# Layer-norm variance, weight splits and token transposes moved to other engines and other places in two decoder blocks

**Profile.** The page is one execution under the profiler, slowest core; times in us unless marked ns, Lnnn a source line. Parts: engine busy times, 40 slices in busy tenths (PEclk is TensorE's granted clock), DMA queues, the critical chain, the costliest instruction groups (busy, mean ns, idle before and its releaser), DMA issues.

```text
span 1977.1 us, 29972 instructions
## 1 busy us (share of the span) xinstructions
PE 1963.2 (99%) x11718; PEld 1724.3 (87%) x11718; DVE 1365.5 (69%) x1681; ACT 1024.6 (52%) x1199; POOL 160.2 (8%) x148
## 2 busy tenths in 40 slices
PE   9999999999999999999999999999999999999998
PEld 8888999888888889988889979978888979978887
DVE  7666667666766666667666656577888566677887
ACT  6444555544454455565444553446555554355554
POOL 0000130000000003003002100040001301000000
PEclk9999999999999999999999999999999999999999
DMA  8554544555455555446554544564554544555552
GB/s 325 191 190 171 192 150 171 184 182 187 171 203 183 188 174 187 150 171 228 191 191 171 186 155 150 197 245 181 183 188 150 196 166 168 198 196 189 186 190 86
DMA packets 54693, 363.82 MB, mean 184 GB/s; under 512 B 6480, under 2 KB 7888, under 8 KB 11728
## 3 DMA queue, kind: packets, MB, share of 16 engines
q1 hardware_dynamic: 49680, 350.01, 49.4%
q0 software_dynamic: 1024, 7.34, 1.0%
q10 hardware_dynamic: 3904, 5.25, 0.9%
HBM read 357.33 MB, written 1.05 MB: 181 GB/s over the span
## 4 chain that ended last, share of the span: by engine, by line
PE 96%; DVE 2%; DMA 1%; ACT 1%; issue 1%; POOL 0%; POOLq 0%; SPq 0%; ACTq 0%; DVEq 0%
PE gate_two L1653 13%; PE up_two L1653 12%; PE bank L1583 9%; PE bank L1585 9%; PE bank L1584 9%; PE gate_two L1583 8%; PE gate_two L1585 8%; PE gate_two L1584 8%; PE gate_two L1655 6%; PE up_two L1655 6%; DMA raw<-stream 1%; PE bank L1769 1%; PE up_two L1800 1%; PE up_two L1784 1%; PE bank L2047 1%
## 5 line engine op out<-in xcount | busy, mean ns | idle before, releaser
L988 DVE TENSOR_TENSOR w_lo<-raw,w_hi 128x2048 fp32r<-128x2048 f32 x313 | 721.3, 2306 | 260.3 <-ACT w_hi L558 260.1
L558 ACT ACTIVATE w_hi<-raw 128x2048 fp32r<-128x2048 f32 x320 | 610.3, 1908 | 81.1 <-PE bank L1585 61.4
L1653 PE MATMUL gate_two<-br_parts,w_hi 128*128 128x512 f32 x1056 | 376.4, 399 | 0.6 <-DVE w_lo L1175 0.5
L1653 PE MATMUL up_two<-br_parts,w_hi 128*128 128x512 f32 x1024 | 364.2, 398 | 0.0
L1655 PE MATMUL gate_two<-br_parts,w_lo 128*128 128x256 f32 x1056 | 296.2, 281 | 0.0
L1655 PE MATMUL up_two<-br_parts,w_lo 128*128 128x256 f32 x1024 | 287.4, 281 | 0.0
L1583 PE MATMUL gate_two<-br_parts,w_hi 128*128 128x256 f32 x928 | 266.4, 287 | 0.0
L1584 PE MATMUL gate_two<-br_parts,w_lo 128*128 128x256 f32 x928 | 262.5, 283 | 0.0
L1585 PE MATMUL gate_two<-br_parts,w_hi 128*128 128x256 f32 x928 | 262.4, 283 | 0.0
L1653 PEld LDWEIGHTS gate_two<-br_parts,w_hi 128*128 128x128 f32 x1056 | 198.4, 188 | 49.5 <-issue 1.4
L1653 PEld LDWEIGHTS up_two<-br_parts,w_hi 128*128 128x128 f32 x1024 | 192.4, 188 | 47.9
(11 more groups left out here) (281 smaller groups left out, 2971.8 us busy)
## 6 DMA issues: line engine op xcount, KB each, us to landing
raw<-stream SPq DMA_DIRECT2D x328, 1024.0 KB, 4.8
area<-rpb POOLq DMA_DIRECT2D x2, 1536.0 KB, 8.9
area<-rows POOLq DMA_DIRECT2D x3, 1024.0 KB, 5.1
raw<-stream SPq DMA_DIRECT2D x8, 256.0 KB, 7.4
softT<-area ACTq DMA_DIRECT2D x32, 64.0 KB, 4.6
konst<-consts SPq DMA_DIRECT2D x1, 1344.0 KB, 8.7
area<-xT ACTq DMA_DIRECT2D x4, 256.0 KB, 6.5
x<-x_rows SPq DMA_DIRECT2D x1, 1024.0 KB, 11.1
```

Of the source, the lines that this page charges most:

```text
L558: act.activation(w_hi[:, s, :], raw[:, s, :], ACT.Copy).then_inc(hi_ready[s], 1)
L988: dve.tensor_tensor(w_lo[:, s, :], raw[:, s, :], w_hi[:, s, :].bitcast(F32), ALU.subtract).then_inc(lo_ready[s], 1)
L1653: pe.matmul(pair[:, f, :, :], w_hi[:, s, at:at + P], parts[:, :, k, :], start=k == 0, stop=False, skip_group_check=True)
```

**Starting point.**

| | before |
|---|---|
| median of 3 runs | 1979.01 us (1978.53 to 1979.49) |
| profiled execution, its own time | 1979.01 us |
| its span in the profile | 1977.1 us |
| matmul engine (PE) busy | 1963.2 us, 99% |
| VectorE (DVE) busy | 1365.5 us, 69% |
| ScalarE (ACT) busy | 1024.6 us, 52% |
| GpSimd (POOL) busy | 160.2 us, 8% |
| granted clock of PE, mean | 0.998 |

**Computes.**

```python
def conv_glu_ffn(x, w_up, conv_w, conv_b, w_down):
    h = x @ w_up
    hp = jnp.pad(h, ((0, 0), (1, 1), (0, 0)))
    h = hp[:, :-2] * conv_w[0] + hp[:, 1:-1] * conv_w[1] + hp[:, 2:] * conv_w[2] + conv_b
    a, b = jnp.split(h, 2, axis=-1)
    return (jax.nn.gelu(a) * b) @ w_down
...
    for i in range(DEPTH):
        proj = x @ w_in[i]
        q_na, k_na, v_na, q_r, k_r, v_r, g_r, gate_a, gate_b = jnp.split(proj, IN_SPLITS, axis=-1)
        ya = neighbourhood_attention(...)
        yb = bidirectional_retention(...)
        merged = jax.nn.sigmoid(gate_a) * (ya @ w_branch_a[i]) + jax.nn.sigmoid(gate_b) * (yb @ w_branch_b[i])
        y = merged @ w_out[i]
        x = layer_norm(DEEPNORM_ALPHA * x + y, ln1_g[i], ln1_b[i])
        ffn = conv_glu_ffn(x, w_up[i], conv_w[i], conv_b[i], w_down[i])
        ple = jax.nn.sigmoid(x @ w_ple_gate[i]) * (p[i] @ w_ple_proj[i])
        x = layer_norm(DEEPNORM_ALPHA * x + ffn + ple, ln2_g[i], ln2_b[i])
    return x
```

**Modification.** The variance plus epsilon of both layer norms is made by ScalarE instead of VectorE. The rear half of chunk 38 gets its upper part from ScalarE and not from VectorE, and both its parts later, among the scaled tiles. The transposes of the second half of the tokens stand in the middle of chunk 37 instead of ahead of it. In the feed-forward walk the split of the next chunk stands at the end of a step instead of early in A and B, and the residual base is made ahead of that split. The remainder of the turned retention heads stands at the end of its step.

```diff
@@ -821,6 +821,10 @@
                 here = Place(1, layer)
                 cur = col2[:, layer, :]
                 split_hi(2, here.uses(2))
+
+                def variance(n, a):
+                    act.wait_ge(ln_moments.sem, here.at(ln_moments, TT * n + a + 1))
+                    act.activation(ms[:, a:a + 1], ln_mv[:, a, 1:2], ACT.Identity, bias=eps5).then_inc(ln_var.sem, 1)
 
                 def normed(n, a):
                     act.wait_ge(ln_offset.sem, here.at(ln_offset, TT * n + a + 1))
@@ -908,7 +912,9 @@
 
                         split_hi_part(36 % SLOTS, rear, here.uses(36) + 1).then_inc(rear_hi.sem, 1)
                     elif m == 35:
+                        variance(0, 0)
                         split_hi_part(m % SLOTS, front, here.uses(m) + 1).then_inc(half_hi.sem, 1)
+                        variance(0, 1)
                         normed(0, 0)
                         normed(0, 1)
                     elif m == 36:
@@ -916,8 +922,10 @@
                             act.activation(ple_tok[:, a, 0:2 * T], flat(banks[4 + a][:, :, :]), ACT.Copy
                                            ).then_inc(ple_kept.sem, 1)
                         scaled_upper(0, (0, 1))
+                        split_hi_part(35 % SLOTS, rear, here.uses(35) + 1).then_inc(hi_ready[35 % SLOTS], 1)
+                        scaled_upper(0, (2, 3))
                         split_hi_part(m % SLOTS, front, here.uses(m) + 1).then_inc(hi_ready[m % SLOTS], 1)
-                        scaled_upper(0, range(2, DT))
+                        scaled_upper(0, range(4, DT))
                     elif not 0 <= m - 18 < RET_HEADS:
                         split_after(here, m)
@@ -927,7 +935,6 @@
                         chunk_done(here, c, turn)
                     if kind == "A":
                         lower_half(up_gate, gate_two).then_inc(gate_part.sem, 1)
-                        split_after(here, c, turn)
                         act.wait_ge(gate_sum.sem, here.at(gate_sum, i + 1))
                         for a in range(2):
                             mid = cur[:, bass.ds(i * 2 + (C_TAP + FT + a), 1)]
@@ -961,15 +967,18 @@
                             hidden_upper(here, PAIRS - 1, att_hi)
                     if kind == "D" and c < CHUNKS[1] - 2:
                         hidden_upper(here, i + 1)
-                    if c == CHUNKS[1] - 2:
+                    if c == CHUNKS[1] - 3:
+                        pass
+                    elif c == CHUNKS[1] - 2:
 
                         if layer < DEPTH - 1:
                             chunk_done(here, c, turn)
                             split_after(here, c, turn)
-                    elif kind == "D" and not final:
+                    elif not final:
                         split_after(here, c, turn)
                 ffn_walk(act, MIX2, step)
                 for a in range(TT):
+                    variance(1, a)
                     normed(1, a)
                 if layer < DEPTH - 1:
                     scaled_upper(1, range(DT))
@@ -1308,8 +1317,6 @@
                 def moments(n, a):
                     dve.wait_ge(z_parts.sem, here.at(z_parts, HALVES * n + (2 * a + 2 if n else 3 + a)))
                     dve.bn_aggr(ln_mv[:, a, :], ln_part[:, a, :, :].rearrange("p h s -> p (h s)")).then_inc(ln_moments.sem, 1)
-                    dve.wait_ge(ln_moments.sem, here.at(ln_moments, TT * n + a + 1))
-                    dve.tensor_scalar(ms[:, a:a + 1], ln_mv[:, a, 1:2], LN_EPS, None, ALU.add).then_inc(ln_var.sem, 1)
 
                 def away(n, a):
@@ -1339,11 +1346,6 @@
 
                     return (dve.scalar_tensor_tensor(out=part, in0=part, scalar=ALPHA, in1=gain, op0=ALU.mult, op1=ALU.mult),
                             dve.scalar_tensor_tensor(out=extra, in0=bias, scalar=ALPHA, in1=extra, op0=ALU.mult, op1=ALU.add))
-
-                def turned_lower(h):
-                    dve.wait_ge(ret_hi.sem, here.at(ret_hi, h + 1))
-                    rest(in_lo[:, 2 * h:2 * h + 2, :], banks[6][:, :, :], in_hi[:, 2 * h:2 * h + 2, :]
-                         ).then_inc(ret_ready.sem, 1)
 
                 for m in range(MIX2):
                     if m in (33, 35):
@@ -1389,8 +1391,6 @@
                         dve.wait_ge(ret_mv.sem, here.at(ret_mv, h + 1))
                         dve.tensor_tensor(group[:, b, :, 10:11], group[:, b, :, 7:8], group[:, b, :, 8:9], ALU.add
                                           ).then_inc(ret_var.sem, 1)
-                        if h >= 2:
-                            turned_lower(h - 2)
                         split_after(here, m)
                         dve.wait_ge(ret_rstd.sem, here.at(ret_rstd, h + 1))
                         if h >= 2:
@@ -1403,8 +1403,12 @@
                         dve.wait_ge(mix_evac.sem, here.at(mix_evac, 16 if h < 2 else 18))
                         dve.tensor_tensor(soft[:, b, :, :], soft[:, b, :, :], silu_tok[:, :, h * RET_V:(h + 1) * RET_V],
                                           ALU.mult).then_inc(ret_gated.sem, 1)
-                    if 2 <= m - 18 < RET_HEADS:
-                        turned_lower(m - 18)
+                    if 0 <= m - 18 < RET_HEADS:
+
+                        h = m - 18
+                        dve.wait_ge(ret_hi.sem, here.at(ret_hi, h + 1))
+                        rest(in_lo[:, 2 * h:2 * h + 2, :], banks[6][:, :, :], in_hi[:, 2 * h:2 * h + 2, :]
+                             ).then_inc(ret_ready.sem, 1)
                     if m in (22, 23):
                         for a in range(2):
                             f = 4 * (m - 22) + 2 * a
@@ -1468,12 +1472,10 @@
                         dve.wait_ge(half_hi.sem, here.at(half_hi, 1))
                         split_lo_part(s, front)
                         away(0, 1)
-
-                        dve.tensor_copy(w_hi[:, s, rear], raw[:, s, rear]).then_inc(hi_ready[s], 1)
-                        dve.wait_ge(hi_ready[s], here.uses(m) + 2)
-                        split_lo_part(s, rear).then_inc(lo_ready[s], 1)
                     elif m == 36:
                         four_tiles(0, 0, C_G1, C_B1)
+                        dve.wait_ge(hi_ready[35 % SLOTS], here.uses(35) + 2)
+                        split_lo_part(35 % SLOTS, rear).then_inc(lo_ready[35 % SLOTS], 1)
                         dve.wait_ge(hi_ready[s], here.uses(m) + 2)
                         split_lo_part(s, front).then_inc(lo_ready[s], 1)
                         four_tiles(0, 4, C_G1, C_B1)
@@ -1528,9 +1528,17 @@
                             hidden_lower(here, PAIRS - 1, att_hi, att_lo)
                     if kind == "D" and c < CHUNKS[1] - 2:
                         hidden_lower(here, i + 1)
-                    if c < CHUNKS[1] - 2 and kind == "D":
-                        split_after(here, c, turn)
-                    elif c == CHUNKS[1] - 3 and layer < DEPTH - 1:
+                    if c == MIX2 + 4:
+                        dve.wait_ge(rows_in, (2 * layer + 1) * 16)
+                    if c == MIX2 + 7:
+
+                        cols = bass.ds(turn * P, P)
+                        part, extra = x_tok[:, :, cols], ple_tok[:, :, cols]
+                        for e in times_gain(part, gain_both[:, :, cols], bias_both[:, :, cols], extra):
+                            e.then_inc(base_step.sem, 1)
+                        dve.wait_ge(base_step.sem, here.at(base_step, turn * 2 + 2))
+                        dve.tensor_tensor(part, part, extra, ALU.add).then_inc(base_ready.sem, 1)
+                    if c < CHUNKS[1] - 3 or c == CHUNKS[1] - 3 and layer < DEPTH - 1:
                         split_after(here, c, turn)
                     elif final:
                         dve.wait_ge(base_ready.sem, here.at(base_ready, DT))
@@ -1545,16 +1553,6 @@
                             elif j == 2:
                                 away(1, 0)
                         moments(1, 1)
-                    if c == MIX2 + 4:
-                        dve.wait_ge(rows_in, (2 * layer + 1) * 16)
-                    if c == MIX2 + 7:
-
-                        cols = bass.ds(turn * P, P)
-                        part, extra = x_tok[:, :, cols], ple_tok[:, :, cols]
-                        for e in times_gain(part, gain_both[:, :, cols], bias_both[:, :, cols], extra):
-                            e.then_inc(base_step.sem, 1)
-                        dve.wait_ge(base_step.sem, here.at(base_step, turn * 2 + 2))
-                        dve.tensor_tensor(part, part, extra, ALU.add).then_inc(base_ready.sem, 1)
                 ffn_walk(dve, MIX2, step)
                 if layer < DEPTH - 1:
                     s = (CHUNKS[1] - 2) % SLOTS
@@ -1945,7 +1943,7 @@
                             e = pe.transpose(turned_z[k][:, a * P:(a + 1) * P], x_tok[:, a, k * P:(k + 1) * P], ident)
                         e.then_inc(z_turned.sem, 1)
 
-                def ple_tokens(c, pair):
+                def ple_tokens(c, pair, between):
                     s = c % SLOTS
```

(5 more changed lines are left out.)

**Outcome.**

| | before | after |
|---|---|---|
| median | 1979.01 us (1978.53 to 1979.49) | 2001.29 us (1999.61 to 2001.72) |
| span of the profiled execution | 1977.1 us | 1998.6 us |
| matmul engine busy | 1963.2 us | 1970.1 us |
| VectorE busy | 1365.5 us, 69% | 1360.5 us, 68% |
| ScalarE busy | 1024.6 us, 52% | 1027.8 us, 51% |

The account below looks back on a forecast made before the run. The prediction took the matmul engine as the bound, busy 1963.2 of 1977.1 us. It added 5.3 us for chunk 38 in two layers and 0.2 us for the variance to 1979.0, giving 1984.5 us, range 1981 to 1989.

Parts of the forecast that it names:

- the later weight splits and the residual base: Feed-forward loop: later splits and earlier residual base move work on engines with slack there; given nothing.
- Chunk 38, the step that was forecast: First scaled tile to chunk 38: +5.0 us; chunk 38 starts 2.6 us later per layer, 5.3 us in the sum.
- the term that the text named as a danger: Matmul engine, after some 3 us idle at chunk 38: should the granted clock drop, the time is nearer 1989 us.
- The retention remainder: Remainder of the turned retention heads, later in its step: moves work on engines with slack; given nothing.
- The variance: Last two norms: ScalarE replaces one tiny VectorE operation by a hand-over, about 0.1 us more at each.
- The strongest way to the other side: Filled transpose waits give back all 6.4 us and chunk 38's split overlaps better than counted: about 1979 us.
- the 0.7 us that the prediction counted: Transposes moved into chunk 37: of the scaled tiles' 1.4 us later start, some 0.7 us returns from filled waits.

**Why the prediction was wrong.**

The direction was right, and it rested on chunk 38, which did cost time; the size was not right: 1984.5 us was forecast and 2001.29 us came, and over half of the increase came from a part that the forecast set at nothing.

**The main cause, which the prediction gave nothing: the feed-forward part.** It said that the later weight splits and the residual base move work on engines that have slack there. Alone they cost 11.8 us (1979.2 to 1991.05 us), over half of the 22.3, and with the split put back early in the gate steps alone the changed kernel fell to 1988.74 us. VectorE is busy for 69% of the whole span, but in the feed-forward loop its work takes 14.23 us of each turn of 16.79 (13.89 us busy and short steps between instructions). In each turn it also stood 2.03 us (0.15 + 0.84 + 1.04) in waits that nothing covered, nearly all for ScalarE's replies, and only the remaining 0.53 us were slack. The split after the addition in a gate step was what covered ScalarE's reply of 1.59 us, and that in an up step the reply of 1.49 us. Moved behind, both came open, while the two waits in the down step were covered instead: 2.03 us of waits became 3.23, less 0.24 us of work (14.23 to 13.99), and the turn went from 16.79 to 17.22 us. The matmul engine fell back by 3.0 and 2.3 us in the loops of the two layers, with this part alone. At the end of the walk the last hidden tile, formerly ready 0.25 us ahead of its use, kept the matmul engine waiting for 2.2 us in each layer.

The Trainium skill, in "Perfetto Trace Analysis", section "Optimization Strategy", says that a kernel may have several regimes with a different most-contended engine in each. The trace agrees that what sets the pace changes, but not by busy time: in the loop of the changed kernel the matmul engine counts as busy for all of a turn of 17.22 us and VectorE for 13.69, and yet VectorE's work and waits set that length.

**Chunk 38, the step that was forecast, held in its mechanism and was undersized.** The prediction added up 5.0 us from the first scaled tile to chunk 38 and had chunk 38 start 2.6 us later in each layer, after some 3 us of idle time. In the changed kernel it was 4.7 us, and the idle time 2.97 us; with this part alone the stage put chunk 38 off by 2.4 us in the first layer and 2.2 in the second. What went beyond is the term that the text named as a danger and left out of the sum: behind the idle time the matmul engine ran at half its clock, which cost another 1.7 us in each layer of the changed kernel, and with this part alone 2.9 us in the first layer and next to nothing in the second. With this part alone the kernel took 7.6 us more, where 5.3 were forecast.

**The retention remainder was taken as free and cost 2.7 us.** Alone it gave 1981.92 us. VectorE's remainder of one head now comes behind the split and the gating of the next one but one, and the transposes of a later head wait 1.4 us for it in each layer. The matmul engine had been without any wait at that place; that says only that its inputs came in time, not by how much.

**The variance** was put at 0.1 us for each of the last two norms. It was not tried alone, so what it costs or gives is not shown; the other three parts sum to 22.1 of the 22.3 us, each with an interval of several us.

**The strongest way to the other side** was that the filled waits ahead of the transposes give back all of their 6.4 us. With chunk 38's part alone the matmul engine came to chunk 38 0.75 us earlier in the first layer and 0.9 in the second, near the 0.7 us that the prediction counted, and then waited there for VectorE. The sum of these waits does not measure it: it read 6.4 to 7.2 us in the traces with the transposes in their old place, and 4.7 to 7.6 us with them moved.

**What to carry to other kernels.**

An operation between handing a tile to another engine and using the reply is cover: before it is moved, add up the engine's turn of that loop as work plus every wait that stays open, and compare it with the turn of the engine that bounds the loop, not the engine's share of the whole span. Where the bounding engine shows no wait, look in the other engines' timelines for the wait that ends at the bounding engine; that is the slack, here 0.53 us of 16.79. A late operation is not bad by itself: the same move in the up steps was free (1979.07 us) and in the gate steps cost 22 us.

**What the runs showed of the hardware that was not expected.**

The granted clock of the matmul engine fell to 0.5 behind single idle gaps of 2.97 us, and the start-to-start time of the same 512-column matmuls went from 0.23 to 0.43 us. These are the stretches at the head of chunk 38 in the last layer after the change:

```profile
1775.30:1777.30 2.00, 1.88 (x6) 1.52 (x7) 2.00 (x4) 0.31 (x1) 0.00 (x0) 0.78 0.41 57
1777.30:1779.50 2.20, 2.20 (x7) 1.71 (x6) 2.20 (x7) 1.76 (x5) 0.00 (x0) 0.50 0.96 406
```

With 13 idle products in that gap it stayed at 1.00. The price of the gap is not fixed: 1.7 us in each layer of the changed kernel; with chunk 38's part alone 2.9 us in the first layer and next to none in the second, behind gaps of the same 2.97 us; and with the feed-forward part alone the matmuls behind the gaps of 2.21 us at the last hidden tile slowed down in one layer and not in the other. The Trainium skill, in "TensorE: Matmul & The Clock Gate", "Part 1: The HAM clock gate", says that the activity monitor's clock gate has two settings alone, half rate (1.2 GHz) and full rate (2.4 GHz). The stretches at 0.50 and 1.00 agree with that, and 0.78 is a stretch that holds both: its first products start 0.23 us apart, its last 0.43.
